# Five filter taps moved from VectorE to GpSimd, with VectorE's running sums in PSUM

## The edit

Taps 0 to 10 stay on TensorE. Taps 11 to 15 go to GpSimd, which works on two channel tiles at once (128 x 512): a product for the first tap, then a product and an addition for each other tap, 9 instructions for each pair, with the sum in ev_sqc. Its first two taps stand before and between the two powers of the attention's norms in its order. VectorE keeps taps 16 to 30, with its running sums in one PSUM bank for each pair, held until the layer norm, and makes one more addition (128 x 512) for each pair. The steps at which the filter yields to the other work on VectorE are as many as before.

```diff
@@ -25,6 +25,7 @@
 NH = 4
 CONV_W = 31
 PE_TAPS = 11
+POOL_TAPS = 5
 PAD = 32
 
 CONSTS = {}
@@ -153,7 +154,7 @@
 
 
     def __init__(self):
-        self.of = {}
+        self.of, self.before = {}, {}
         self.restart()
 
     def restart(self):
@@ -162,6 +163,7 @@
     def take(self, user):
         b = self.of[user] = self.free.pop(0)
         before, self.had[b] = self.had.get(b), user
+        self.before[user] = before
         return b, before
 
     def take_pair(self, one, two):
@@ -417,6 +419,7 @@
                 self.ml = sb("ev_ml", [128, 8, S], F32R, c)
                 self.u = sb("ev_u", [128, 4, PAD + S], c=c)
                 self.acc = sb("ev_acc", [128, 4, S], c=c)
+                self.tap = sb("ev_tap", [128, 2, S], c=c)
                 self.taps = sb("ev_taps", [128, 4, PE_TAPS, 128], c=c)
                 self.sq = sb("ev_sqc", [128, 4, S], c=c)
                 self.rs = sb("ev_rs", [128, S], c=c)
@@ -865,6 +868,7 @@
                         yield
                         for j in range(2):
                             done("ev u", j0 + j)
+                        B.take(("ev acc", j0))
                         if not j0:
                             yield from x_cols(g, 0, 512)
                             yield from x_cols(g, 512, 256)
@@ -908,6 +912,8 @@
                     transposed("swa", m.o, 4)
 
                 def layer_norm():
+                    for j0 in (0, 2):
+                        done("ev acc", j0)
                     ps = room(("ev mean",))
                     e.wait_ge(*K.at("ev conv"))
                     for j in range(4):
@@ -2069,29 +2075,38 @@
                     e.wait_ge(*K.at("ev ch"))
                     e.wait_ge(*K.at("ev pad"))
 
+                    def acc(j):
+                        return bk("ev acc", j - j % 2)[:, 256 * (j % 2):256 * (j % 2) + 256]
+
                     def add_first(j0):
-                        e.wait_ge(*K.at("ev tap mm", j0))
+                        both = m.acc[:, j0:j0 + 2, :]
+                        e.wait_ge(*K.at("pool conv", j0, PE_TAPS + POOL_TAPS - 1))
                         for j in (j0, j0 + 1):
                             e.wait_ge(*K.at("conv", j, CONV_W - 1))
-                        e.tensor_tensor(m.acc[:, j0:j0 + 2, :], m.acc[:, j0:j0 + 2, :], two(bk("ev tap", j0)),
-                                        ALU.add).then_inc(
+                        e.tensor_tensor(both, m.sq[:, j0:j0 + 2, :], two(bk("ev acc", j0)), ALU.add).then_inc(
+                            *K.inc("conv", ("ev", ("ev acc", j0))))
+                        e.wait_ge(*K.now("conv"))
+                        e.wait_ge(*K.at("ev tap mm", j0))
+                        e.tensor_tensor(both, both, two(bk("ev tap", j0)), ALU.add).then_inc(
                             *K.inc("conv", ("ev", ("ev tap", j0)), *([("ev conv",)] if j0 else [])))
 
+                    first = PE_TAPS + POOL_TAPS
                     for jj in ((0, 1), (2, 3)):
                         e.wait_ge(*K.at("ev u", jj[1]))
-                        for k in range(PE_TAPS, CONV_W):
+                        e.wait_ge(*K.at("ev", B.before["ev acc", jj[0]]))
+                        for k in range(first, CONV_W):
                             for j in jj:
                                 src = m.u[:, j, PAD - (CONV_W - 1) + k:][:, 0:S]
-                                if k == PE_TAPS:
-                                    w = e.tensor_scalar(m.acc[:, j, :], src, m.cw[:, j, k:k + 1], m.cw[:, j, 31:32],
+                                if k == first:
+                                    w = e.tensor_scalar(acc(j), src, m.cw[:, j, k:k + 1], m.cw[:, j, 31:32],
                                                         ALU.mult, ALU.add)
                                 else:
                                     e.wait_ge(*K.at("conv", j, k - 1))
-                                    w = stt(m.acc[:, j, :], src, m.cw[:, j, k:k + 1], m.acc[:, j, :], ALU.mult, ALU.add)
+                                    w = stt(acc(j), src, m.cw[:, j, k:k + 1], acc(j), ALU.mult, ALU.add)
                                 w.then_inc(*K.inc("conv", ("conv", j, k)))
-                            if jj[0] and (k - PE_TAPS) % 3 == 2 or not jj[0] and k % 2 == 0:
+                            if jj[0] and k in (18, 20, 22, 24, 26, 28) or not jj[0] and (k < 21 or k % 2 == 0):
                                 yield
-                                if jj[0] and k == PE_TAPS + 11:
+                                if jj[0] and k == 24:
                                     add_first(0)
                     yield
                     yield
@@ -2587,11 +2602,34 @@
                 r = r.rearrange("p t h -> p (t h)")
                 root(r, r, n, (P, "hn"))
 
+            def conv(m):
+                e.wait_ge(*K.at("ev ch"))
+                e.wait_ge(*K.at("ev pad"))
+                for jj in ((0, 1), (2, 3)):
+                    e.wait_ge(*K.at("ev u", jj[1]))
+                    sl, o = slice(jj[0], jj[0] + 2), m.sq[:, jj[0]:jj[0] + 2, :]
+                    for k in range(PE_TAPS, PE_TAPS + POOL_TAPS):
+                        src = m.u[:, sl, PAD - (CONV_W - 1) + k:][:, :, 0:S]
+                        by = m.cw[:, sl, k:k + 1].broadcast_to([128, 2, S])
+                        if k == PE_TAPS:
+                            e.tensor_tensor(o, src, by, ALU.mult).then_inc(*K.inc("pool_conv", ("pool conv", jj[0], k)))
+                        else:
+                            e.tensor_tensor(m.tap[:, :, :], src, by, ALU.mult).then_inc(*K.inc("pool_conv"))
+                            e.wait_ge(*K.now("pool_conv"))
+                            e.tensor_tensor(o, o, m.tap[:, :, :], ALU.add).then_inc(*K.inc("pool_conv", ("pool conv", jj[0], k)))
+                            e.wait_ge(*K.now("pool_conv"))
+                        yield
+
             def even(m):
                 norm(m.g)
                 e.memset(m.u[:, :, 0:PAD], 0.0).then_inc(*K.inc("pad", ("ev pad",)))
+                taps = conv(m)
+                next(taps)
                 head_norm("ev q", m.hr[:, :, :], 16)
+                next(taps)
                 head_norm("ev k", m.hk[:, :, :], 4)
+                for _ in taps:
+                    pass
                 e.wait_ge(*K.at("ev var"))
                 root(m.vr[:, 2:4], m.vr[:, 0:2], 2, ("ev pow",))
```

## What the kernel has to compute

```python
u = a_val * jax.nn.sigmoid(a_gate)
u = lax.conv_general_dilated(u, conv_w[:, None, :].astype(u.dtype), (1,), ((CONV_WIDTH - 1, 0),),
                             dimension_numbers=('NWC', 'WIO', 'NWC'),
                             feature_group_count=CONV_CH) + conv_b
u = jax.nn.silu(layer_norm(u, ln_g, ln_b))
...
o, _, _ = banded_attention(q, k, v, SWA_WINDOW - 1, ...)
return jnp.concatenate([u, o.reshape(b, s, -1)], axis=-1) @ w_out
```

## Where the time went without the edit

| what | before |
|---|---|
| median of 3 runs | 1791.27 us |
| profiled execution: its time / its span | 1794.49 / 1792.3 us |
| TensorE busy over the span | 99% |
| VectorE / ScalarE / GpSimd busy over the span | 71% / 53% / 2% |
| even mixer, 215 to 265 us: TensorE, VectorE busy of 50 us | 47.93, 48.90 us |
| even mixer, 265 to 275 us: TensorE, VectorE busy of 10 us | 8.09, 5.71 us |
| granted TensorE clock, 265 to 275 us / 275 to 285 us | 1.00 / 0.66 of full |
| 76 multiply-adds of the filter into ev_acc on VectorE | 475 to 493 ns each |

### Its profile

One profiled execution on the slowest core, in us unless ns is written; L12 is line 12 of the kernel. 1 busy time (PEld: TensorE's weight loads), 2 busy tenths in 40 slices (PEclk: granted clock), 3 DMA queues, 4 the chain that ended last, 5 costly groups with the idle time before them and its releaser, 6 DMA issues.

```text
span 1792.3 us, 24908 instructions
## 1 busy us (share of the span) xinstructions
PE 1775.2 (99%) x9702; PEld 1511.4 (84%) x9702; DVE 1271.8 (71%) x1933; ACT 948.2 (53%) x1346; POOL 30.2 (2%) x39
## 2 busy tenths in 40 slices
PE   9999999999999999999999999999999999999998
PEld 8888878888888888788888788888888878888887
DVE  7774795776577657777656977777756778677774
ACT  6554655555455546555545545455544644555553
POOL 0000000000000001000000000000000000000000
PEclk9999999999999999999999999999999999999999
DMA  8666523666566555366655534556655443456653
GB/s 272 191 179 201 176 71 96 197 183 194 175 200 184 194 176 182 107 198 189 193 183 180 179 118 130 180 182 188 190 191 171 141 156 129 152 184 194 190 195 108
DMA packets 227678, 309.25 MB, mean 173 GB/s; under 512 B 22558, under 2 KB 176318, under 8 KB 227562
## 3 DMA queue, kind: packets, MB, share of 16 engines
q1 hardware_dynamic: 227398, 307.35, 55.0%
q10 hardware_dynamic: 164, 0.30, 0.0%
HBM read 306.57 MB, written 1.05 MB: 172 GB/s over the span
## 4 chain that ended last, share of the span: by engine, by line
PE 90%; DVE 6%; ACT 2%; issue 1%; SPq 0%; DMA 0%; POOL 0%; POOLq 0%; ACTq 0%; DVEq 0%
PE ps L645 26%; PE ps L596 15%; PE ps L598 15%; PE ps L597 14%; PE ps L647 13%; DVE wlo L1733 2%; PE ps L1141 1%; PE ps L608 1%; PE ps L816 1%; DVE ev_acc L1742 1%; PE ps L842 1%; ACT whi L1239 1%; PE ps L829 1%; PE ps L784 0%; DVE m_scr L1742 0%
## 5 line engine op out<-in xcount | busy, mean ns | idle before, releaser
L1733 DVE TENSOR_TENSOR wlo<-staging,whi 128x1024 fp32r<-128x1024 f32 (+1 forms) x580 | 692.9, 1211 | 336.7 <-ACT whi L1239 336.3
L1239 ACT ACTIVATE whi<-staging 128x1024 fp32r<-128x1024 f32 (+1 forms) x580 | 606.3, 1050 | 476.9 <-PE ps L598 293.1
L645 PE MATMUL ps<-hT,whi 128*128 128x512 f32 x1984 | 624.0, 396 | 0.6 <-DVE wlo L1733 0.6
L647 PEld LDWEIGHTS ps<-hT,wlo 128*128 128x128 f32 x1984 | 372.7, 188 | 88.0
L647 PE MATMUL ps<-hT,wlo 128*128 128x256 f32 x1984 | 389.8, 278 | 0.0
L645 PEld LDWEIGHTS ps<-hT,whi 128*128 128x128 f32 x1984 | 302.0, 189 | 0.8 <-DVE wlo L1733 0.8
L596 PE MATMUL ps<-whi,fh 128*128 128x512 f32 x504 | 196.1, 389 | 0.0
L597 PE MATMUL ps<-wlo,fh 128*128 128x512 f32 x504 | 196.1, 389 | 0.0
L598 PE MATMUL ps<-whi,fl 128*128 128x512 f32 x504 | 196.1, 389 | 0.0
L596 PE MATMUL ps<-whi,hT 128*128 128x512 f32 (+3 forms) x464 | 184.7, 398 | 0.8 <-DVE wlo L1733 0.6
L598 PE MATMUL ps<-whi,hT 128*128 128x512 f32 (+3 forms) x464 | 177.4, 382 | 0.0
(11 more groups left out here) (349 smaller groups left out, 1913.2 us busy)
## 6 DMA issues: line engine op xcount, KB each, us to landing
staging<-in_w_in SPq DMA_DIRECT2D x92, 512.0 KB, 3.4
staging<-in_ffn_w_gate SPq DMA_DIRECT2D x84, 512.0 KB, 4.4
staging<-in_ffn_w_up SPq DMA_DIRECT2D x84, 512.0 KB, 4.5
staging<-in_ffn_w_down SPq DMA_DIRECT2D x84, 512.0 KB, 4.1
staging<-in_w_ffn_gate SPq DMA_DIRECT2D x44, 512.0 KB, 4.4
staging<-in_w_ffn_up SPq DMA_DIRECT2D x44, 512.0 KB, 4.6
staging<-in_w_ffn_down SPq DMA_DIRECT2D x44, 512.0 KB, 4.2
staging<-in_od_w_in SPq DMA_DIRECT2D x16, 512.0 KB, 4.3
```

The lines of the kernel that those rows point to most:

```text
L645: e.matmul(o, wh[:, kk, j * 128:j * 128 + 128], hT[:, k, :], start=k == 0, stop=False)
L647: m = e.matmul(o[:, 0:256], wl[:, kk, j * 128:j * 128 + 128], hTh[:, k, :], start=False, stop=k == KD - 1)
L1239: e.activation(high(u)[:, 0:n], stage[u % NS][:, 0:n], ACT.Copy).then_inc(*K.inc("hi", ("hi", u)))
L1733: e.tensor_tensor(low_of(u)[:, 0:n], stage[u % NS][:, 0:n], high(u)[:, 0:n].bitcast(F32), ALU.subtract).then_inc(*K.inc("lo", ("lo", u)))
```

## Forecast, written ahead of the run

TensorE was taken to bound the kernel, so only its idle gaps could be won: 2.1 us at most, against a wait of about 0.7 to 1 us for the keys, net about 1 us, giving 1790.3 us, range 1786.5 to 1795.

## Measured

The kernel needs nearly the same time, 0.17% more.

| | before | after |
|---|---|---|
| median, measured together (20 runs each) | 1792.74 us (1790.42 to 1798.7) | 1795.81 us (1793.24 to 1799.57) |
| profiled execution: its time / its span | 1794.49 / 1792.3 us | 1799.14 / 1797.0 us |
| granted TensorE clock, 245 to 255 us | 1.00 | 0.83 |
| granted TensorE clock, 275 to 285 / 285 to 295 us | 0.66 / 1.00 | 0.90 / 0.93 |
| VectorE busy over the span | 1271.8 us | 1269.9 us |

The ratio is 1.0017, 95% interval [1.0009, 1.0025]: the changed kernel is about 3 us slower, above the predicted range.

The account below looks back on a forecast made before the run.

Parts of the forecast that it names:

- VectorE reaches the attention's scores sooner: In the attention, VectorE's lighter filter was to close TensorE gaps of 0.70 and 1.36 us, 2.1 us at most.
- The sum of 6.8 us saved on VectorE: In VectorE's filter, 20 multiply-adds fewer (8.2 us) less two new additions of 0.69 us; what TensorE cannot use becomes idle time.
- The clock, counted only as a chance to win: After 275 us, a closed gap could shorten TensorE's stretch at clock 0.66 and win another 2 to 3 us.
- The rival: GpSimd instructions slowed to 3.4 us, second pair some 7 us late, layer norm waits: about 1797 us; slower by over 0.2%: 0.15.
- estimated 1.4 us: A wide GpSimd instruction in the filter, priced by no row, was taken as twice VectorE's 0.69 us.
- A multiply-add with its sum in PSUM: In VectorE's filter, sums in PSUM were expected to cost about the same for each instruction.
- The 1.17 us at the end: TensorE's gap at 274.2 us, after the filter in a chain of short steps between engines, was to stay.
- The two gaps of 0.70 and 1.36 us: TensorE's gaps behind the attention's exponentials (244.5 us) and VectorE's sum (257.1 us) were to close.
- The keys: GpSimd's key-norm power, behind tap 12, ends late; VectorE's key scaling slips; TensorE waits about 0.7 to 1 us to transpose.

## Review

### Why the prediction was wrong

**The outcome.** Predicted were 1790.3 us, 1786.5 to 1795, with 0.65 for "within 0.2%". Measured were 1795.81 us against 1792.74 us, ratio 1.0017 [1.0009, 1.0025]: within 0.2% by its middle, but clearly a loss where a gain of 1 us was forecast. The range was also set around 3 runs of the kernel before with a median of 1791.27 us; 20 runs of it have a median of 1792.74 us and reach up to 1798.7 us.

**The main cause.** Of about 3 us lost, the traces show 1.9 us as the change's own, between the queries' transposition and the next layer (70.79 us, before 68.90), and they come from this: GpSimd's wide products and additions stand in VectorE's way in the SBUF, in the one stretch where VectorE is needed in time. Between 233 and 247 us five VectorE instructions got 3.26 us longer (splits 1.22 to 1.85 us, the keys' scaling 0.42 to 1.26 us), so VectorE scaled the second pair's product 3.2 us later, counted from the transposition of the queries. TensorE, which did not wait at that point before, waited 2.88 us for it. When GpSimd's taps were held back until that work was done, the splits took 1.21 us and this wait was 0.56 us; with all taps back on VectorE and the sums still in PSUM it was 0.56 us as well. Neither won the total back (ratios 1.0014 and 1.0016): these runs show the cause of the waits, not of every microsecond of the medians.

**The step that failed: "VectorE reaches the attention's scores sooner".** VectorE reached that point later: it began to scale the second pair's product 9.64 us after TensorE began to transpose the queries, before the change 6.48 us. The sum of 6.8 us saved on VectorE (20 multiply-adds less two additions) counted the instructions rightly, but it was no time won ahead of the scores. In the first pair, which lies ahead of them, the filter's first five steps lost two multiply-adds each. There ScalarE, busy almost without a break, sets the pace of the splits, and VectorE waits 0.56 to 1.54 us before a split where the profile before has 0.29 us or none. The last five steps kept their four multiply-adds each, and GpSimd's disturbance, which the forecast took as nothing for VectorE, came on top. VectorE's busy time over the whole kernel fell by 1.9 us (1271.8 to 1269.9), not by 6.8.

**A wait not foreseen: the PSUM bank.** Two banks held for the sums shift the order in which banks are given out, and the second scores got the bank of the product that VectorE had still to read. But the bank is mostly the place and not the cause: with VectorE undisturbed the wait for it was 0.56 us, and with the sums put into another bank, 2.90 us stood before the transposes of the exponentials, because ScalarE's exponentials come behind a tanh that needs the same VectorE result.

**The clock, counted only as a chance to win.** Behind the 2.88 us wait the granted clock fell: 0.83 on average from 245 to 255 us, a part of it at the lower of its two levels (1.2 of 2.4 GHz), and 12 taps took 4.45 us, where the next group of 12 took 2.86 us. That is 1.6 us more, but it is not a net loss of the profiled executions. In the profile before, the low stretch lay later (0.66 from 275 to 285 us); in the profile after, those slices have 0.90 and the next 0.93. Behind the queries' transposition, what is missing to the full clock adds up to 3.4 us in each (10 us times 0.34, and times 0.17 + 0.10 + 0.07).

**The rival was right in its mechanism and wrong in its place.** "GpSimd and VectorE disturb each other in SBUF" was named as the way to a loss, but as GpSimd's lateness for the second pair. GpSimd was in time (done at 259.6 us; VectorE took the sums at 261.6 and 274.1 us). The one that came late was VectorE.

**What held.** GpSimd's wide product takes 1.04 us and its addition 1.29 us undisturbed, estimated 1.4 us. A multiply-add with its sum in PSUM costs VectorE what it did in SBUF: four in 1.65 us and 1.67 us (only the first product of a tile is longer, two in 0.99 us instead of 0.74). The 1.17 us at the end stayed.

**What came out right by luck.** The two gaps of 0.70 and 1.36 us were forecast to close because VectorE would come sooner. They closed because TensorE, held up by 0.75 and 2.88 us ahead of them, came later: VectorE's addition of the first pair, the end of the second gap, starts 25.5 us after the queries' transposition, 22.3 us before the change. Where the 2.88 us wait fell away, gaps were there again: 2.90 us at the place of the first with the other bank, 1.69 us at the place of the second with GpSimd's taps held back. The keys cost TensorE 0.75 us (0.99 with the parameters loaded earlier), forecast 0.7 to 1 us because GpSimd's power for their norm would end late behind a tap. But the power ended at 237.09 us, and VectorE came to the scaling of the keys only at 237.27 us, straight from a split. The wait came from the disturbance: one small instruction ahead of the scaling took 0.95 us instead of 0.17, and the scaling 1.26 instead of 0.42.

**The sum.** With the mixer's parameters loaded earlier in both kernels, so that their varying arrival is out of the comparison, the medians are 1792.64 and 1796.14 us, still 3.5 us apart. The profiled executions of that pair are 2.2 us apart, and 2.0 us of it lies between the queries' transposition and the next layer; new waits of 2.88 and 0.99 us less closed ones of 1.35 and 0.82 us make 1.7 us. The other 1.3 us of the medians' distance stands in no trace: the profiled execution of the kernel before was the slowest of its 11 runs. The clock may be in it, since the fastest run of either kernel has a mean granted clock of 1.000 or 0.999 and the slowest 0.997, but that is not shown.

**Which VectorE instructions were held up.** In these traces a multiply-add with one SBUF and one PSUM operand keeps its time beside GpSimd's wide instructions, and one with two SBUF operands does not: with the running sums moved back to SBUF and GpSimd's taps kept, four multiply-adds took 5.25 us instead of 1.66, and the kernel 1808.95 us, ratio 1.0093 [1.0077, 1.0109]. The Trainium skill, "SBUF — State Buffer", section "Who interferes with whom", says that a VectorE instruction with two SBUF inputs contends with a GpSimd instruction that reads SBUF, and that whichever comes first holds the shared way in for its whole length. The trace agrees: a VectorE product with two SBUF inputs, 0.16 us long in the profile before, began at 245.76 us during a GpSimd addition and ended with it (246.32 and 246.31 us), and a GpSimd addition begun inside a split took 2.13 us instead of 1.29. Two rows of the trace lie outside that sentence. A VectorE instruction with a single SBUF input (128x4) took 0.95 us instead of 0.17, begun 0.11 us after a GpSimd product and ended with it. And a split with two SBUF inputs kept its 1.21 us beside GpSimd's small power (128x4, 1.02 us).

**Left open.** Whether the held banks cost anything by themselves: with the sums in PSUM and no tap on GpSimd the ratio was 1.0016 [1.0006, 1.0026], as much as with the change. Yet TensorE's waits in the mixer that differ from before sum to 2.13 us (0.56, 0.87 and 0.70), where they were 2.06 us (0.70 and 1.36), and its profiled execution had a 2.8 us wait for the parameters ahead of the mixer. No run has the sums in PSUM, no tap on GpSimd and the parameters loaded earlier. Open too is where the 1.3 us go that no trace shows.

### What to carry to other kernels

Work taken off an engine is won only in the stretch where another engine waits for it; look whether the removed instructions lie ahead of the wait, or where the engine only idles in their place. A gap that closes is not yet time won: here two closed because the engine behind them came later. Before giving GpSimd wide SBUF work, list what VectorE does beside it with two SBUF operands, and count a wait for each (here up to 1.1 us, where a wide GpSimd instruction alone took 1.0 to 1.3 us); a running sum in PSUM keeps VectorE's own chain out of it. Holding PSUM banks from a rotation changes who follows whom in every bank, so read off the new order which instruction's result a product now waits for.

### What the runs showed of the hardware that was not expected

- Tiny instructions are stretched beside GpSimd too: a VectorE product of 128x2 elements took 0.56 us instead of 0.16, and 1.04 us in the run with GpSimd's taps held back.
- With the sums in SBUF, VectorE lost nearly all of the contest: its four multiply-adds went from 1.67 to 5.25 us, while GpSimd's additions beside them took 1.32 us against 1.29 us beside PSUM sums.
- The landing of nine small parameter loads, issued at the same time (198 us) in both profiles, made TensorE wait 0.66 us in one and 1.82 us in the other, and a mean clock of 0.83 from 205 to 215 us followed the longer wait. Loading them one weight unit earlier narrowed the runs of the kernel before from 1790.4 to 1797.61 us (21 runs) down to 1790.2 to 1793.93 us (11 runs). The changed kernel's runs did not narrow: 1793.24 to 1799.57 us (20 runs) and 1793.58 to 1799.26 us (11 runs).
